# One hybrid layer with routed experts: x1 sent to the experts without its norm, part of expert 1 loaded before the routing, 4 MB transfers from the third step on

**Profile.** The page is one execution under the profiler, slowest core; times in us unless marked ns, Lnnn a source line. Parts: engine busy times, 40 slices in busy tenths (PEclk is TensorE's granted clock), DMA queues, the critical chain, the costliest instruction groups (busy, mean ns, idle before and its releaser), DMA issues.

```text
span 1384.3 us, 20630 instructions
## 1 busy us (share of the span) xinstructions
PE 1306.0 (94%) x8039; PEld 748.6 (54%) x8039; DVE 503.4 (36%) x1125; ACT 151.6 (11%) x305; POOL 124.6 (9%) x225
## 2 busy tenths in 40 slices
PE   6999999989999999999999989999999999999996
PEld 4777787767776554444444444444444444444442
DVE  2223799995025322222222222322222322222222
ACT  1012343003116000000000000000000000000000
POOL 0000009940000000000000000000000000000000
PEclk9999999999999999999999999999999999999998
DMA  9953142173334999999999999999999999999993
GB/s 347 316 194 111 43 160 84 60 268 122 122 125 187 370 426 426 425 424 425 424 426 427 425 425 425 424 425 426 426 425 424 425 425 425 426 426 416 426 425 121
DMA packets 68222, 458.70 MB, mean 331 GB/s; under 512 B 11835, under 2 KB 14357, under 8 KB 35534
## 3 DMA queue, kind: packets, MB, share of 16 engines
q1 hardware_dynamic: 55765, 440.54, 77.0%
q10 hardware_dynamic: 8105, 13.08, 2.8%
q0 software_dynamic: 4320, 4.65, 1.0%
HBM read 464.03 MB, written 8.18 MB: 341 GB/s over the span
## 4 chain that ended last, share of the span: by engine, by line
PE 52%; DMA 46%; issue 1%; DVE 1%; ACT 0%; SPq 0%; ACTq 0%; DVEq 0%
DMA wbuf<-in_w 45%; PE bank L704 13%; PE bank L1005 13%; PE bank L836 9%; PE bank L973 4%; PE bank L1032 3%; PE bank L677 3%; PE bank L650 3%; DMA x_sb<-in_x_prompt 1%; PE bank L922 1%; PE bank L978 0%; PE bank L944 0%; PE bank L719 0%; PE bank L759 0%; PE bank L893 0%
## 5 line engine op out<-in xcount | busy, mean ns | idle before, releaser
L1005 PE MATMUL bank<-wbuf,reg 128*64 128x256 f32 x3968 | 464.3, 384 | 45.6 <-DMA wbuf<-in_w 43.8
L1005 PEld LDWEIGHTS bank<-wbuf,reg 128*64 128x64 f32 x3968 | 273.8, 137 | 283.2 <-issue 96.3
L1091 DVE TENSOR_TENSOR x_sb<-x_sb,bank 128x512 f32<-128x512 f32 (+1 forms) x260 | 166.7, 684 | 265.6 <-PE bank L973 261.5
L1032 PE MATMUL bank<-wbuf,reg 128*64 128x512 f32 x992 | 223.6, 598 | 0.5 <-ACT reg L622 0.5
L704 PE MATMUL bank<-reg,wbuf 128*128 128x288 f32 x768 | 190.1, 406 | 0.0
L704 PEld LDWEIGHTS bank<-reg,wbuf 128*128 128x128 f32 x768 | 144.4, 190 | 38.2
L1032 PEld LDWEIGHTS bank<-wbuf,reg 128*64 128x64 f32 x992 | 66.4, 136 | 155.8 <-issue 135.6
L973 PE MATMUL bank<-reg 64*128 64x512 f32 x496 | 139.8, 642 | 1.1 <-DVE reg L1447 1.1
L836 PE MATMUL bank<-reg,wbuf 128*128 128x288 f32 x512 | 126.8, 409 | 3.8 <-issue 3.8
L1192 DVE SCALAR_TENSOR_TENSOR reg<-reg,small 128x256 f32<-128x256 f32 x348 | 122.8, 429 | 0.0
L836 PEld LDWEIGHTS bank<-reg,wbuf 128*128 128x128 f32 x512 | 97.9, 192 | 31.1 <-issue 4.1
(11 more groups left out here) (204 smaller groups left out, 537.1 us busy)
## 6 DMA issues: line engine op xcount, KB each, us to landing
wbuf<-in_w SPq DMA_DIRECT2D x186, 2048.0 KB, 24.6
wbuf<-in_w_in SPq DMA_DIRECT2D x28, 1024.0 KB, 11.8
wbuf<-in_w_out SPq DMA_DIRECT2D x16, 1024.0 KB, 10.1
x_sb<-in_x_prompt ACTq DMA_DIRECT2D x4, 1024.0 KB, 6.1
h_rows<-reg ACTq DMA_DIRECT2D x2, 1024.0 KB, 4.7
out<-x_sb SPq DMA_DIRECT2D x4, 512.0 KB, 4.2
reg<-in_cache_k ACTq DMA_DIRECT2D x1, 1024.0 KB, 14.4
x_sb<-in_cache_v ACTq DMA_DIRECT2D x1, 1024.0 KB, 12.0
```

The source lines that it names most:

```text
L1005: ins = pe.matmul(bank[b][BLK * half_:BLK * half_ + BLK, 0:256], xw[:, 2 * (k % 8) + k // 8, :], w[:, k, 256 * half_:256 * half_ + 256], s ...
L1032: ins = pe.matmul(bank[2 + part_][BLK * half_:BLK * half_ + BLK, :], hT[:, c % 2, c // 2, :], w[:, c, 1024 * half_ + 512 * part_:1024 * ha ...
L1091: return dve.tensor_tensor(out, a, b, ALU.add)
```

**Timings so far.**

| | before |
|---|---|
| median of 3 runs | 1388.48 us |
| profiled execution, its time | 1386.47 us |
| its span | 1384.3 us |
| TensorE busy | 1306.0 us (94%) |
| granted TensorE clock, mean | 0.994 |
| DMA, mean over the span | 331 GB/s |
| chain that ended last: TensorE / DMA | 52% / 46% |
| loads of 2 MB into the weight buffers | 186 |

**Task.**

```python
h2 = rms_norm(x1, norm2_g)
g_idx = top_1(softmax(h2 @ w_rg + b_rg))
e_top = top_2(softmax((h2 @ w_re + b_re)[group g_idx]))
gate  = g_top * e_top / sum(e_top)
# each expert e, for its tokens xb = h2[rows]
y = x1 + sum over (token, expert) of gate * ((silu(xb @ w1[e]) * (xb @ w3[e])) @ w2[e])
# w1, w3: 32 x 2048 x 512, w2: 32 x 512 x 2048
```

**Patch.** Four things are done together.

- The normalised copy `h2` is gone. x1 itself is stored as rows and gathered; the factor of the norm of each token (`rstd_of`) is applied after w1 and w3, as the scale of the Silu and in the product of the two. `dispatch`, for the first step, multiplies x1 from the left so that the tokens come out turned; `turn_tokens` does the later steps with 32 products of 64x64 where 8 turns of 128x128 were.
- Expert 1 is always the second step. Its first 5 MB (w1, and 1 MB of w3) are loaded into the place of `h2` before the routing is known.
- From the third step on w1 and w3 are loaded by one transfer of 4 MB each, when TensorE has gone through the whole buffer; w2 stays at two of 2 MB. The third step's w1 goes into its buffer in two halves, after the first step's w1.
- Blocks beyond an expert's first 64 tokens come after the first blocks of all experts.

```diff
+STATIC = 2
 # sync engine
             for b, done, count in ((2, yh_ps, KT), (0, y_ps, 12), (1, y_ps, KT)):
                 sp.wait_ge(done, count)
                 expert(b, 0, lambda c: None)
+            sp.wait_ge(yt_ps, 4)
+            sp.wait_ge(outs, OUTS_MIX)
+            for i, (b, c, size) in enumerate(((0, 0, 2), (0, 2, 2), (1, 0, 1))):
+                sp.dma_start(next_w[i], weights(b, 1, c, size)).then_inc(next_in[i], 16)
             sp.wait_ge(steps_ready, 1)
             n = step_count(sp)
-            with sp.Fori(1, NSTEP) as s:
+            with sp.If(2 < n):
+                e = sp.value_load(steps_i[0:1, 2:3], min_val=0, max_val=NE - 1)
+                sp.wait_ge(w_free[0][1], 1)
+                sp.dma_start(view(wbuf[0], 0, 2 * CK * GC), weights(0, e, 0, 2)).then_inc(w_in_sem[0][0], 16)
+                sp.wait_ge(h1_ps, 1)
+                sp.dma_start(view(wbuf[0], 2 * CK * GC, 2 * CK * GC), weights(0, e, 2, 2)).then_inc(w_in_sem[0][0], 16)
+            freed(1, 1)(1)
+            sp.dma_start(view(wbuf[1], CK * GC, CK * GC), weights(1, 1, 1, 1)).then_inc(w_in_sem[1][0], 16)
+            freed(1, 1)(3)
+            sp.dma_start(view(wbuf[1], 2 * CK * GC, 2 * CK * GC), weights(1, 1, 2, 2)).then_inc(w_in_sem[1][2], 16)
+            expert(2, 1, freed(2, 1))
+            with sp.If(2 < n):
+                e = sp.value_load(steps_i[0:1, 2:3], min_val=0, max_val=NE - 1)
+                sp.wait_ge(h3_ps, 2)
+                sp.dma_start(wbuf[1][:, :], weights(1, e, 0, NCH)).then_inc(w_in_sem[1][0], 16)
+                expert(2, e, freed(2, 2))
+            with sp.Fori(3, NSTEP) as s:
                 with sp.If(s < n):
                     e = sp.value_load(steps_i[0:1, bass.ds(s, 1)], min_val=0, max_val=NE - 1)
-                    for b in range(3):
-                        expert(b, e, lambda c: sp.wait_ge(w_free[b][c] if c < NCH - 1 else (h1_ps, h3_ps, ye_ps)[b], s))
+                    for b in range(2):
+                        sp.wait_ge((h1_ps, h3_ps)[b], s)
+                        sp.dma_start(wbuf[b][:, :], weights(b, e, 0, NCH)).then_inc(w_in_sem[b][0], 16)
+                    expert(2, e, freed(2, s))
 # TensorE
-            def dispatch(s):
...
+            def dispatch():
+                pe.wait_ge(window_ready, 3)
+                for k in range(KT):
                     for i, (t0, nt) in enumerate(TILES):
-                        for half_ in range(2):
-                            at = 1024 * half_ + 512 * part_
-                            ins = pe.matmul(bank[4 + part_][BLK * half_:BLK * half_ + BLK, :], window[0:nt, i, :],
-                                            h2[0:nt, i, at:at + 512], start=(i == 0), stop=(i == 2))
+                        ins = pe.matmul(bk(4 + k // 8, BLK, at=BLK * (k % 8)),
+                                        x3[0:nt, i, :].rearrange("t (p k) -> t k p", k=KT)[:, k, :], window[0:nt, i, :],
+                                        start=(i == 0), stop=(i == 2))
             def turn_tokens(s):
...
-                    for j in range(4):
-                        c = 4 * part_ + j
-                        ins = turn(bk(4 + part_, P, at=P * j), xd[:, P * c:P * c + P])
+                for k in range(KT):
+                    for h in range(2):
+                        own = slice(BLK * h, BLK * h + BLK)
+                        ins = pe.matmul(bank[4 + k // 8][own, BLK * (k % 8):BLK * (k % 8) + BLK],
+                                        xd[own, :].rearrange("t (p k) -> t k p", k=KT)[:, k, :], ident[own, own],
+                                        start=True, stop=True)
 # in head: the waits on a load
-                        if c % 2 == 0:
+                        first = isinstance(s, int) and s == 1
+                        own = first and (b, c) in ((0, 0), (0, 1), (0, 2), (0, 3), (1, 0))
+                        if own:
...
+                                pe.wait_ge(next_in[i], 16)
+                        elif first and (b, c) == (1, 1):
+                            pe.wait_ge(w_in_sem[1][0], base + 16)
+                        elif isinstance(s, int) and c % 2 == 0 or c == 0:
                             pe.wait_ge(w_in_sem[b][c], base + 16 * s)
-                        if isinstance(s, int) and s == 0 and (b, c) == (0, NCH - 1):
+                        if isinstance(s, int) and s == 0 and (b, c) == (1, 0):
                             slots()
 # ScalarE
-            for i, (t0, nt) in enumerate(TILES):
-                act.activation(h2[0:nt, i, :].rearrange("t (k p) -> t k p", k=KT),
-                               x3[0:nt, i, :].rearrange("t (p k) -> t k p", k=KT), ACT.Copy,
-                               scale=misc[0:nt, 13 + i:14 + i]).then_inc(h2_ready, 1)
...
-                act.activation(h1s, bk(0, 256), ACT.Silu).then_inc(h1_sb, 1)
+                act.activation(h1s, bk(0, 256), ACT.Silu, scale=rstd_of[:, bass.ds(s, 1)]).then_inc(h1_sb, 1)
 # VectorE
-                mul(hg, h1s, bk(1, 256)).then_inc(hg_ready, 1)
+                dve.scalar_tensor_tensor(hg, bk(1, 256), rstd_of[:, bass.ds(s, 1)], h1s, ALU.mult, ALU.mult
+                                         ).then_inc(hg_ready, 1)
```

More of the change, by code:

```diff
@@ L177, in hybrid_layer @@
         assert 6 * T <= 1024 + 3 * T
[L179 to L182, removed]
+        next_w = [reg[:, CK * GC * at:CK * GC * (at + size)] for at, size in ((0, 2), (2, 2), (4, 1))]
+        o = 5 * CK * GC
+        x1T = view(reg, o, KT, T)
         xd = reg[:, o:o + 1024]
@@ L191, in hybrid_layer @@
         h1s, hg, hT = reg[:, o:o + 256], reg[:, o + 256:o + 512], view(reg, o + 512, 2, 2, BLK)
-        o += 768
-        window = view(reg, o, 3, BLK)
-        o += 3 * BLK
+        assert o + 768 <= 5 * CK * GC + KT * T
+        o = 5 * CK * GC + KT * T
+        lT = view(reg, o, T)
+        window = view(reg, o + T, 3, BLK)
+        o += T + 3 * BLK
+        sq_junk = view(reg, o, 512)
         ohr = view(reg, o, 6, P)
[L196 to L199, removed]
+        ohs = view(reg, o + 6 * P, 6, 4 * NSTEP)
+        o += 6 * (P + 4 * NSTEP)
+        assert o <= 2 * KT * T + (NH + NKV) * T + CJ * (PAST + TP) + CJ * NB * (PAST + TB) + 4 * T
         rt0 = o = 2 * KT * T + (NH + NKV) * T + CJ * (PAST + TP) + CJ * NB * (PAST + TB) + 4 * T
@@ L213, in hybrid_layer @@
         hot1, hot2, hot = part(3, NE), part(3, NE), part(3, NE)
-        cnt, nblk, cum, sid = (part(NE) for _ in range(4))
-        rnk, blk, stp = (part(3, 2) for _ in range(3))
-        tle, tab, rank0 = part(NE), part(1), part(3)
+        cnt = part(NE)
+        nblk, cum, sid = (part(2, NE) for _ in range(3))
+        rnk, blk, stp, later = (part(3, 2) for _ in range(4))
+        tle, tab, rank0, past = part(2, NE), part(1), part(3), part(1)
         gsum, gates, tokid = part(3), part(3, 2), part(3)
         rbc = part(NG + NE)
-        junk = part(12, NE)
-        gate_of, tok_of, idx_f, half = part(NSTEP), part(NSTEP), part(NSTEP), part(1)
+        junk = part(18, NE)
+        gate_of, tok_of, rstd_of, idx_f, half = part(NSTEP), part(NSTEP), part(NSTEP + 1), part(NSTEP), part(1)
         idx_all = part(NSTEP).bitcast(U32)
         eps = misc[:, 0:1]
-        sq_junk = view(reg, CJ * T, 512)
         diag = prob[:, 0, 0:3 * P].rearrange("p (i t) -> p i t", i=3)
         rms = rr[:, 0, :]
-        h2_rows = nc.dram_tensor("h2_rows", (T, D), F32, kind="Internal").ap()
+        x1_rows = nc.dram_tensor("x1_rows", (T, D), F32, kind="Internal").ap()
         bank = [ctx.enter_context(nc.psum_tensor(f"bank{b}", [P, 512], F32)) for b in range(8)]
@@ L254, in hybrid_layer @@
             sem(n) for n in ("yh_ps", "yh_sb", "y_ps", "yT_a", "yT_v", "yt_ps", "x1_part", "wr_zero", "lT_ps", "lT_sb"))
-        h2_ms, h2_sum, h2_rt, h2_rec, h2_ready = (sem(n) for n in ("h2_ms", "h2_sum", "h2_rt", "h2_rec", "h2_ready"))
+        h2_ms, h2_sum, h2_rt, h2_rec = (sem(n) for n in ("h2_ms", "h2_sum", "h2_rt", "h2_rec"))
         x1T_ps, x1T_v, x1T_a, wr_gain = sem("x1T_ps"), sem("x1T_v"), sem("x1T_a"), sem("wr_gain")
@@ L261, in hybrid_layer @@
         ohs_ready, rows_ps, rows_ready = sem("ohs_ready"), sem("rows_ps"), sem("rows_ready")
-        h2_stored, gathered, chosen_ready = sem("h2_stored"), sem("gathered"), sem("chosen_ready")
+        x1_stored, gathered, chosen_ready = sem("x1_stored"), sem("gathered"), sem("chosen_ready")
+        next_in = [sem(f"next_in{i}") for i in range(3)]
         sum_ps, sum_sb, last_ps, last_sb, y_out = (sem(n) for n in ("sum_ps", "sum_sb", "last_ps", "last_sb", "y_out"))
-        xd_ps, xd_a, xd_v, xw_ps, xw_ready = (sem(n) for n in ("xd_ps", "xd_a", "xd_v", "xw_ps", "xw_ready"))
+        xw_ps, xw_ready = sem("xw_ps"), sem("xw_ready")
         h1_ps, h3_ps, h1_sb, hT_ready, ye_ps, ye_a, ye_v, idx_set = (
@@ L325, in _, with weights @@
             group(1, out_part(0, 1), 0)
+            def weights(b, e, c, size):
+                if b < 2:
```

(149 more changed lines are left out.)

**Effect.** Slower: a run takes 3.7% more time than it did.

The kernel after takes 1439.06 us (median of 4 runs, 1436.92 to 1440.19), before 1388.22 us (median of 4): a ratio of 1.0368, 95% interval 1.035 to 1.0386. That is 51 us slower. The profiled execution has a span of 1438.1 us, 53.8 us more than before.

What follows compares the result with a forecast made beforehand. The prediction took the stream of weight loads, 30.18 us a step, to bound the kernel. With nothing gained at the stream's start and 4.9 us lost at the last step, 1388.5 + 4.9 = 1393.4; predicted 1393.5 us, range 1387 to 1401.

Steps and rivals of the forecast that it cites:

- 2 us for the 32 small products: Later steps' token turn: 1 us a step added for two turns of 32 products, from 0.124 us halved, replacing eight.
- TensorE at about 29 us a step: Later steps: with the longer turn TensorE needs about 29 us a step, still under the loads' 30.18 us.
- a turn dearer than I think: Later steps' token turn: a higher cost would make TensorE the limit, above 1400 us; no chance of its own.
- 1.5 us for it: First step: 1.5 us added for the new dispatch, in timing the load of w1 for the fourth step.
- Nothing is gained at the start of the stream: Fourth step's w1 load: waits for TensorE to finish the third's w1, issued at 520 us against 520.4 before.
- the 12.3 us of the 5 MB ahead: Before the routing: 5 MB loaded early are worth 12.3 us of the stream at 425 GB/s, spent at once.
- 4.9 us are lost at the last step: Last step: with w1 in one 4 MB transfer it starts 2.10 MB / 425 GB/s = 4.9 us later.

**Why the prediction was wrong.**

The forecast was 1393.5 us, slower for one reason: that with w1 and w3 loaded by transfers of 4 MB the last step starts 4.9 us later. The time was 1439.06 us, because two costs of TensorE were sized far too small. The direction came out right for another reason: in the kernel after, TensorE waits for no load of weights from the second step on, so the 4.9 us of the forecast are not in its time.

- **The turn of the later steps, the main cause with 27 us.** The forecast took 2 us for the 32 small products that turn a step's tokens, from 0.124 us for one turn of 128, halved, and so left TensorE at about 29 us a step, under the 30.18 us of the loads: this is the step that failed. A float32 product stands in the trace as two passes (matmul instructions) and a turn as one. The price of a pass, 62 ns, was about right, the count was not: 64 passes at 58 ns took 3.69 us, where eight turns had taken 1.0 us. A step of TensorE rose from some 27.9 to 30.77 us, above the 30.04 us in which the loads, w1 and w3 in one transfer each, bring a step's weights, and over 29 steps 27.1 us were lost. With only this turn put back the kernel took 1409.85 us, 29 us less, and waited for its weights again. The forecast named "a turn dearer than I think", above 1400 us, but counted products and not passes, though in the rows 32 products stood as 64 passes and ten turns as ten.
- **The dispatch of the first step, the second cause.** The forecast added 1.5 us for it, with no row behind the figure. It took 26.84 us, where dispatch and turns had taken 6.93 us: 19.9 us more. It has 96 passes, each with a new load of 128 columns of weights for only 64 columns of work, read 64 bytes apart and for all but the first 2 us at a granted clock of 0.50, which is 1.2 GHz. The first products with w1 began 20.6 us later and the second step 26.65 us later. Of the 6 us between, 2.3 us are the first 80 passes after the dispatch, still partly at half the clock (11.19 us, against 8.85 us where the clock held), 2.7 us the longer turn before the second step, and the rest is mainly a wait of 0.6 us for the gather and longer products for the slots. With the dispatch of before put back, on x1, the clock held and the kernel took 1425.34 us, 13.7 us less. It did not give all back, since that form, too, took 10.87 us on x1 in place of 5.74 us on the copy. Reading the weights of the new dispatch side by side left it at 24.98 us: a pass took 0.15 us side by side at the full clock, 0.24 us with the stride, and 0.27 us at half the clock either way. Why the clock fell stays open.
- **"Nothing is gained at the start of the stream": the kind of wait was right, its place and size not.** The forecast let the early loads run into one wait, w1 of the fourth step behind w1 of the third, and came out level with before. With turn and dispatch put back the queue stood still earlier, for 21.3 us, until TensorE was through the second step's w3 and the third step's w3 could be loaded; the transfers were idle for some 11 us of that. The first load after the routing was issued 6.8 us later, too. So the 12.3 us of the 5 MB ahead were more than spent: all of w1 of the sixth step was in at 596.47 us, before at about 590.6. What the 5 MB are worth by themselves was not tried alone.
- **"4.9 us are lost at the last step": right about the start, but not the whole sum.** With turn and dispatch put back the last step did start when all of w1 was in. But transfers of 4 MB brought a step's weights in 30.05 us where halves took 30.19 us, some 4 us over 27 steps, which the forecast had left out of its sum. With turn and dispatch put back the kernel took 1394.23 us with whole transfers and 1392.34 us with halves, and the intervals overlap. That the first of these lies near the forecast of 1393.5 us is luck: the start of the stream, taken as level, was 5.8 us late, and the transfers gave most of the 4.9 us back.

Two pages of the Trainium skill bear on this. "TensorEngine Tiling (Array Packing)", Gotcha 2, says that a column-tiled array does not go together with the transpose mode for float32. That fits the form of the new turn, ordinary products in 64x64 tiles; no run here tried a turn in such a tile. "Advanced Engine Details and Errata", SBUF Cachelines, says that an access that goes to another 16-byte line each time pays a penalty. The trace agrees: at the full clock the same load of 128 columns took 303 ns at a step of 64 bytes and 196 ns side by side.

**What to carry to other kernels.**

A copy that looks like waste may be a layout: dropping the normalised copy saved ScalarE work that TensorE did not wait for and made TensorE read x1 64 bytes apart, in 64 passes a step where 8 had been. (The runs with the eight turns put back leave the features in another order; they price the turn and are no finished kernel.) When an engine has 2 us of room in a step of 30, price every new instruction of it in passes, from a row of the same kind (product or turn, columns loaded, columns streamed), before counting on the room. And early loads are worth what the next full buffer leaves of them: follow the queue to its next wait.

**What the runs showed of the hardware.**

- Strided reads by TensorE cost on both operands. As weights, 128 columns 64 bytes apart loaded in 303 ns (5 loads) against 196 ns side by side (11 loads) at the full clock; as the moving operand, 24 passes of 512 columns took 10.87 us against 5.74 us, both at a granted clock of 1.00.
- The granted clock fell to 0.50 in the dispatch although the profile shows TensorE busy all the time. The stretch of 442 to 448 us of the kernel after, then of the one with only the dispatch of before put back (stretch, length, busy us and count of PE, PEld, DVE, ACT, POOL, then the granted clock, DMA share, GB/s):

```profile
442.00:448.00 6.00, 6.00 (x23) 5.17 (x23) 3.73 (x45) 0.00 (x0) 0.00 (x0) 0.57 0.35 149
```

```profile
442.00:448.00 6.00, 5.99 (x14) 0.91 (x16) 4.44 (x50) 0.47 (x1) 0.00 (x0) 1.00 0.48 203
```

PE is busy in all of both, in the first with passes of 64 columns and a load of 128 columns for each, in the second with passes of 512 columns. With 8 products of 512 columns put among the 48 small ones the clock was 0.50 as well, from 448 to 478 us. Which difference makes it fall is not shown.
- With w1 and w3 in one transfer of 4 MB each a step's 12 MB came in 30.05 us, with two of 2 MB each in 30.19 us, one trace of each. The kernel before, with halves, shows 30.18 us.
- A float32 product stands in the trace as two passes (32 products of the turn as 64, 48 of the dispatch as 96), a float32 turn as one (10 as 10).
